# Packed column tiles in the modulation matvec, and expert tiles with paired weight splits, an earlier transpose of the first half and one y copy

## The chip, the cores and the metric

One core of a Trainium2 chip runs one layer of a streaming encoder. The metric is the device time of one execution in microseconds, the median over several. Engines are named PE (TensorE; PEld is its weight load), ACT (ScalarE), DVE (VectorE), POOL (GpSimd) and SP (SyncE). All arithmetic is fp32; the large products are split into a high and a low part in a rounded fp32 type (fp32r) and made of three matmuls.

## What is computed

1056 frames (1024 of a prompt, 32 of a sample) of width D = 1024 pass one layer:

```python
mod = silu(c) @ W_ada + b_ada          # (2, 6*1024), for two sequences
h = RMSNorm(x) * (1 + scale1) + shift1
# projection h @ W_in, 4 retention heads and 4 HGRN2 heads, chunkwise recurrences, gates
x = x + gate1 * mixer_out
h = RMSNorm(x) * (1 + scale2) + shift2
# top-1 group of 4, then top-2 experts of 4 inside it, 16 experts in all:
for e in range(16):
    hid = silu(h @ W_gate_e[e]) * (h @ W_up_e[e])
    y = y + combine[:, e:e+1] * (hid @ W_down_e[e])
x = x + gate2 * y                      # then a final RMSNorm
```

The matvec of the first line has only two rows (c of the prompt and of the sample), but reads W_ada of 1024 x 6144.

## The kernel before

Tokens lie in NT = 9 tiles of up to 128 frames, D in KD = 8 blocks of 128. The kernel is a row of phases with a barrier between them. Each phase is one program per engine, written out by hand; the order on an engine is the order of the code, and engines wait for one another on semaphores only.

**phase_condition.** It computes the first 2048 columns of mod (shift1, scale1) in four blocks b of 512 columns, 2 MB of weights each. SP loads W_ada into w_ada_in, which has two slots, and x into xt, which has three. PE multiplies a block at L247, with cT (silu(c) turned, two columns a block) as the stationary side and eight matmuls of 512 moving columns; each gives two rows in PSUM. DVE copies them into mod_row (L308). Between the blocks PE transposes the x tiles (L261) that ACT and DVE have normalised. At i == 7 sixteen small transposes (L253) turn mod_row into mod_col, DVE adds the bias (L312), and h is scaled with it for everything that follows.

**phase_mixers.** R = 4 rounds, each for one retention head and one HGRN2 head. SP brings 16 units of 512 KB per round through the four slots of raw: units 0 to 7 are of W_in, units 8 to 15 are of the other 4096 columns of W_ada, 1024 per round. A round begins with 12 turned pieces of the projection (L703 to L705) and goes on with steps i = 0 to 10, one token tile each. In a step PE does project (L729 to L731), one matvec `condition(v)` at L812 if 1 <= i <= 8 (2 x 128 outputs of one slot), scores (L744 to L766), turn_out (L824), retention_scores and mix. ACT makes the decays (L567, L571) from what it copied of PSUM (L621), k_dec (L644), squares and norms of the output (L595 to L604), and normed (L612). POOL makes the level products (L495) and refines the norm (L514). DVE has q_in (L905), the rotary products (up to L994) and in gated(i) the gates (L954), with the addition of b_ada to one eighth of ada_row (L949) before them. After its last step a round's ada_row goes to memory by a DMA that ACT issues (L683); L554 loads ACT's table of functions for the next round.

**phase_experts.** Each expert has one, two or more tiles of 128 gathered tokens, 25 tiles for 16 experts. `one(x)` loops over the extra tiles and then does the expert's last tile. Weights lie in CH = 12 chunks of 128 x 1024: gate and up in chunks 0 to 7, down in 8 to 11. There is one raw set (loaded one expert ahead by SP) and one split set, w_hi (ACT, L1613) and w_lo (DVE, L1664, w_lo = raw - w_hi). In the last tile of an expert both engines split the next expert's chunks as the PE has finished with each (semaphore used). PE in a tile: two halves of 24 matmuls (L1740 to L1742), turn_h(0) (L1750), turn_x (L1723: the eight transposes of the next tile's tokens), turn_h(1), then the down-projection into two banks ps_y (L1764 to L1766). ACT: x_high (L1619), silu (L1633), h_high (L1637), half of y (L1649); DVE: x_low (L1669), product (L1685), h_low (L1690), the other half of y (L1703). POOL issues its work in order: a copy of one column of token numbers (L1573), the indirect gather of the rows into the one buffer x_rows (L1577), and the store of y (L1598). A gather thus stands behind the store of the tile before it, and brings what turn_x of its own tile transposes, the tokens of the next tile:

```python
pool.wait_ge(xt_done, pool.snap(t + 1))
gather(column, pool.snap(t + 2))
pool.wait_ge(y0_done, pool.snap(t + (1 + PRIMED)))
pool.wait_ge(y1_done, pool.snap(t + (1 + PRIMED)))
pool.dma_start(s.y_scr[bass.ds(row, P), :], y[:, :]).then_inc(y_stored, 16)
```

At the start of each expert the engines read its plan (start row and number of extra tiles) into registers.

## Time and profile before

| | us |
|---|---|
| median of 3 runs (lowest, highest) | 1462.02 (1461.01, 1463.92) |
| the profiled execution | 1462.52 |
| its span, first to last instruction | 1460.9 |
| condition stage until mod_col (L312) | 55.2 |
| mixers | 83 to 717 |
| experts | 894 to 1396 |

Over the whole span the page gives PE 1201.8 us busy (82%), DVE 866.7 (59%), ACT 638.0 (44%) and POOL 216.6 (15%), at a mean granted clock of 0.92, and 147 GB/s. These are means over stages with different limits, so each stage is read by itself: in the table of stretches for its busy times, then in the timeline and the waits for what each engine waited for. A releaser in brackets is inferred from semaphores.

### The profile page before, as it was taken

How to read it: one execution, taken by the hardware profiler on the slowest of the kernel's cores; microseconds unless marked ns; L12 is line 12 of the kernel's file. 1: busy time of each engine (PE TensorE's matmuls, PEld its weight loads, DVE VectorE, ACT ScalarE, POOL GpSimd, SP SyncE). 2: the span in 40 equal slices, each digit the busy share in tenths (PEclk: the TensorE clock that was granted, in tenths of full speed). 3: DMA queues.
4: the chain of work that ended last, by engine and by line, in shares of the span. 5: the costliest groups of instructions: out<-in, count | busy, mean ns of one | idle time of the engine just before them, and what ended most of it. 6: DMA issues, size and time to landing. Idle time of an engine off the chain costs nothing. (4 is left out here: it accounts for less than half of the span.)

```text
span 1460.9 us, 25004 instructions
## 1 busy us (share of the span) xinstructions
PE 1201.8 (82%) x7899; PEld 971.0 (66%) x7900; DVE 866.7 (59%) x1812; ACT 638.0 (44%) x1250; POOL 216.6 (15%) x307
## 2 busy tenths in 40 slices
PE   6479998999899989999489972989899999899900
PEld 1178776977597768877368751777677777777800
DVE  2614883368526872488545666677755575557339
ACT  3333554444434453345422213466544465446224
POOL 0200220022102220122000113011111101011132
PEclk9779999999999999999699985999899999999965
DMA  7512212221222122320453315979966696766155
GB/s 281 166 44 80 63 55 64 74 64 55 62 67 73 55 59 60 88 80 16 161 142 117 120 52 185 336 259 322 318 222 213 216 327 198 278 230 230 58 193 209
DMA packets 201385, 215.29 MB, mean 147 GB/s; under 512 B 15368, under 2 KB 166464, under 8 KB 201024
## 3 DMA queue, kind: packets, MB, share of 16 engines
q1 hardware_dynamic: 179136, 174.40, 37.6%
q0 software_dynamic: 10064, 34.42, 6.4%
q10 hardware_dynamic: 12112, 5.41, 1.3%
q8 instruction: 56, 0.92, 0.3%
q14 instruction: 17, 0.14, 0.0%
HBM read 187.40 MB, written 26.79 MB: 147 GB/s over the span
## 5 line engine op out<-in xcount | busy, mean ns | idle before, releaser
L703 PE MATMUL mixers_ps_proj<-early_h_hi,mixers_w_hi 128*128 128x352 f32 x384 | 127.7, 333 | 32.6 <-POOL mixers_a_hg L482 27.6
L1740 PE MATMUL experts_ps_g<-experts_w_hi,experts_x_hi 128*128 128x512 f32 x384 | 150.5, 392 | 2.2 <-DVE experts_x_lo L1669 2.2
L1742 PE MATMUL experts_ps_g<-experts_w_hi,experts_x_lo 128*128 128x512 f32 x384 | 150.2, 391 | 0.0
L1741 PE MATMUL experts_ps_g<-experts_w_lo,experts_x_hi 128*128 128x512 f32 x384 | 150.2, 391 | 0.0
L1664 DVE TENSOR_TENSOR experts_w_lo<-all_raw,experts_w_hi 128x1024 fp32r<-128x1024 f32 x96 | 113.9, 1223 | 28.3 <-ACT experts_w_hi L1613 25.2
L495 POOL TENSOR_TENSOR mixers_k_lv<-mixers_decay,mixers_hk 128x1024 f32<-128x1024 f32 (+2 forms) x40 | 79.1, 1981 | 334.4 <-ACT mixers_decay L571 334.4
L729 PE MATMUL mixers_ps_proj<-mixers_w_hi,early_h_hi 128*128 128x512 f32 (+1 forms) x288 | 119.1, 413 | 9.9 <-DVE mixers_w_lo L856 9.9
L704 PE MATMUL mixers_ps_proj<-early_h_lo,mixers_w_hi 128*128 128x352 f32 x384 | 125.8, 328 | 0.0
L705 PE MATMUL mixers_ps_proj<-early_h_hi,mixers_w_lo 128*128 128x352 f32 x384 | 125.8, 328 | 0.0
L1664 DVE TENSOR_TENSOR experts_w_lo<-experts_raw_more,experts_w_hi 128x1024 fp32r<-128x1024 f32 x96 | 111.8, 1222 | 14.5 <-ACT experts_w_hi L1613 13.1
L731 PE MATMUL mixers_ps_proj<-mixers_w_hi,early_h_lo 128*128 128x512 f32 (+1 forms) x288 | 113.7, 395 | 0.0
L730 PE MATMUL mixers_ps_proj<-mixers_w_lo,early_h_hi 128*128 128x512 f32 (+1 forms) x288 | 113.4, 394 | 0.0
L1613 ACT ACTIVATE experts_w_hi<-all_raw 128x1024 fp32r<-128x1024 f32 x96 | 97.7, 1055 | 13.6 <-PE experts_ps_g L1742 11.0
L856 DVE TENSOR_TENSOR mixers_w_lo<-all_raw,mixers_w_hi 128x1024 fp32r<-128x1024 f32 x32 | 43.3, 1366 | 93.7 <-ACT mixers_w_hi L529 93.7
L703 PEld LDWEIGHTS mixers_ps_proj<-early_h_hi,mixers_w_hi 128*128 128x128 f32 x384 | 74.5, 194 | 34.4 <-POOL mixers_a_hg L482 27.8
L1613 ACT ACTIVATE experts_w_hi<-experts_raw_more 128x1024 fp32r<-128x1024 f32 x96 | 94.4, 1059 | 0.0
L1740 PEld LDWEIGHTS experts_ps_g<-experts_w_hi,experts_x_hi 128*128 128x128 f32 x384 | 72.6, 189 | 17.6 <-issue 2.6
L1741 PEld LDWEIGHTS experts_ps_g<-experts_w_lo,experts_x_hi 128*128 128x128 f32 x384 | 72.7, 189 | 15.1
L1742 PEld LDWEIGHTS experts_ps_g<-experts_w_hi,experts_x_lo 128*128 128x128 f32 x384 | 72.6, 189 | 15.2
L1764 PE MATMUL experts_ps_y<-experts_w_hi,experts_h_hi 128*128 128x512 f32 x192 | 80.8, 421 | 0.3
L1765 PE MATMUL experts_ps_y<-experts_w_lo,experts_h_hi 128*128 128x512 f32 x192 | 78.0, 406 | 0.0
L1274 PE MATMUL output_ps_o<-output_w_hi,output_o_hi 128*128 128x512 f32 (+1 forms) x144 | 61.7, 428 | 19.8 <-DVE output_o_lo L1304 19.8
(269 smaller groups left out, 2613.9 us busy)
## 6 DMA issues: line engine op xcount, KB each, us to landing
experts_raw_more<-in_W_down_e_dram SPq DMA_DIRECT2D x128, 256.0 KB
all_raw<-in_W_gate_e_dram SPq DMA_DIRECT2D x96, 256.0 KB, 5.9
all_raw<-in_W_up_e_dram SPq DMA_DIRECT2D x96, 256.0 KB, 6.6
all_raw<-in_W_in_dram SPq DMA_DIRECT2D x32, 512.0 KB, 4.2
all_raw<-in_W_ada_dram SPq DMA_DIRECT2D x32, 512.0 KB, 3.9
y_scratch<-experts_y POOLq DMA_DIRECT2D x24, 512.0 KB
condition_w_ada_in<-in_W_ada_dram SPq DMA_DIRECT2D x4, 2048.0 KB, 8.1
experts_raw_more<-in_W_gate_e_dram SPq DMA_DIRECT2D x32, 256.0 KB
```

The costliest lines, as they stand in the source:

```text
L703: pe.matmul(out, whi, xhi, start=(k == 0), stop=False)
L704: pe.matmul(out, whi, xlo, start=False, stop=False)
L705: last = pe.matmul(out, wlo, xhi, start=False, stop=(k == KD - 1))
L729: pe.matmul(out, xhi, whi, start=(k == 0), stop=False)
L730: pe.matmul(out, xhi, wlo, start=False, stop=False)
L731: last = pe.matmul(out, xlo, whi, start=False, stop=(k == KD - 1))
L1613: act.activation(w_hi[:, c], raw[c], ACT.Copy).then_inc(hi_done, 1)
L1664: dve.tensor_tensor(w_lo[:, c], raw[c], f32(w_hi[:, c]), ALU.subtract).then_inc(lo_done, 1)
L1740: pe.matmul(out, x_hi[:, k, :], w_hi[:, c, at], start=(k == 0), stop=False)
L1741: pe.matmul(out, x_hi[:, k, :], w_lo[:, c, at], start=False, stop=False)
L1742: ins = pe.matmul(out, x_lo[:, k, :], w_hi[:, c, at], start=False, stop=(k == KD - 1))
L1764: pe.matmul(ps_y[m][:, :], h_hi[:, f, :], w_hi[:, 8 + f, at], start=(f == 0), stop=False)
```

## The change

There are three edits.

First, the matvec. cT is widened from 2 to 32 columns, 30 of them zero. Each matmul of 512 columns becomes four of 128 columns that write partitions 0, 32, 64 and 96 of one PSUM region, each with its 32 stationary columns on a quarter of the array's columns. mod_row is then 128 partitions wide, and four full transposes replace the sixteen small ones. In the mixers the same form takes four slots of raw in one go, at i = 2 and i = 5, in place of one slot in each of eight steps. The bias load becomes four DMAs, the store of ada_row four DMAs as well, and L949 happens for i = 0 and 3.

Second, the order in an expert tile: turn_h(0) stands inside the second half, turn_h(1) after the first quarter of the down-projection; ACT and DVE are ordered to match.

Third, the splits are of two chunks each, and ACT copies all of y.

```diff
@@ phase_condition @@
-        mod_row = sb("mod_row", [2, 4, 512])
+        mod_row = sb("mod_row", [P, 4, P])
...
-                        last = pe.matmul(ps_ada[b % 2][0:2, :], s.cT[:, k, :], w_ada[:, b % 2, k, :],
-                                         start=(k == 0), stop=(k == KD - 1))
+                        for q in range(4):
+                            last = pe.matmul(ps_ada[b % 2][32 * q:32 * q + 32, 0:P], s.cT[:, k, :],
+                                             w_ada[:, b % 2, k, q * P:(q + 1) * P],
+                                             start=(k == 0), stop=(k == KD - 1))
...
-                    for j in range(16):
-                        last = pe.transpose(ps_mod[:, 2 * j:2 * j + 2],
-                                            mod_row[:, j // 4, (j % 4) * P:(j % 4 + 1) * P], ident[0:2, 0:2])
+                    for b in range(4):
+                        last = pe.transpose(ps_mod[:, b * P:(b + 1) * P], mod_row[:, b, :], ident)
...
+            dve.memset(s.cT[:, :, :], 0.0).then_inc(cleared, 1)
             dve.wait_ge(cols_t, 1)
-            dve.tensor_copy(s.cT[:, :, :], ps_col[:, 0:16].rearrange("p (s k) -> p k s", s=2)).then_inc(cols_done, 1)
+            dve.wait_ge(cleared, 1)
+            dve.tensor_copy(s.cT[:, :, 0:2], ps_col[:, 0:16].rearrange("p (s k) -> p k s", s=2)).then_inc(cols_done, 1)
@@ phase_mixers, SyncE @@
-                    sp.wait_ge(ada_done, sp.snap(g * 8 + (u - 3 + PRIMED)))
+                    sp.wait_ge(ada_done, sp.snap(g * 2 + PRIMED))
...
-                    sp.wait_ge(ada_done, sp.snap(g * 8 + (u - 11 + PRIMED)))
+                    sp.wait_ge(ada_done, sp.snap(g * 2 + (1 + PRIMED)))
...
-                    sp.dma_start(ada_bias[:, :], a["b_ada"][0:1, bass.ds(at, D)].broadcast_to([2, D]))\
-                      .then_inc(bias_in, 16)
+                    for q in range(4):
+                        sp.dma_start(ada_bias[32 * q:32 * q + 32], bias[:, bass.ds(head, 1), q]
+                                     .rearrange("o r b n -> (o r) b n").broadcast_to([32, 2, P])).then_inc(bias_in, 16)
@@ phase_mixers, ScalarE @@
-                        act.dma_start(s.mod_scr[:, bass.ds(act.snap(g * D), D)], ada_row[:, :]).then_inc(ada_out, 16)
+                        for q in range(4):
+                            act.dma_start(row[:, bass.ds(n["round"], 1), q].rearrange("s r b n -> s (r b) n"),
+                                          ada_row[32 * q:32 * q + 2]).then_inc(ada_out, 16)
@@ phase_mixers, TensorE @@
-                def condition(v):
-                    u = 8 + v
-                    pe.wait_ge(out_done, n[9] + max(v - 1, 0))
-                    pe.wait_ge(raw_in[u % 4], n[64] + 16 * (u // 4 + 1))
+                def condition(b):
+                    pe.wait_ge(out_done, n[9] + 3 * b)
+                    for q in range(4):
+                        pe.wait_ge(raw_in[q], n[64] + 16 * (b + 3))
                     for k in range(KD):
-                        last = pe.matmul(ps_ot[0:2, 2 + v % 2, :], s.cT[:, k, :], raw[:, u % 4, k, :],
-                                         start=(k == 0), stop=(k == KD - 1))
+                        for q in range(4):
+                            last = pe.matmul(ps_ot[32 * q:32 * q + 32, 2 + b, :], s.cT[:, k, :], raw[:, q, k, :],
+                                             start=(k == 0), stop=(k == KD - 1))
...
-                    if 1 <= i <= 8:
-                        condition(i - 1)
+                    if i in (2, 5):
+                        condition(i // 5)
@@ phase_mixers, VectorE @@
-                    if i < 8:
+                    if i in (0, 3):
...
-                        last = dve.tensor_tensor(ada_row[:, at], ps_ot[0:2, 2 + i % 2, :], ada_bias[:, at], ALU.add)
+                        last = dve.tensor_tensor(ada_row[:, i // 3], ps_ot[:, 2 + i // 3, :], ada_bias[:, i // 3], ALU.add)
@@ phase_experts, GpSimd @@
-                pool.wait_ge(y0_done, pool.snap(t + (1 + PRIMED)))
-                pool.wait_ge(y1_done, pool.snap(t + (1 + PRIMED)))
+                pool.wait_ge(y_done, pool.snap(t + (1 + PRIMED)))
@@ phase_experts, ScalarE @@
-                act.activation(w_hi[:, c], raw[c], ACT.Copy).then_inc(hi_done, 1)
+                act.activation(w_hi[:, 2 * p:2 * p + 2], raw_pair[p], ACT.Copy).then_inc(hi_done, 1)
...
-                act.activation(y[:, 0:512], ps_y[0][:, :], ACT.Copy).then_inc(y0_done, 1)
+                act.activation(y[:, :], ps_y.rearrange("p m n -> p (m n)"), ACT.Copy).then_inc(y_done, 1)
@@ phase_experts, VectorE (its split likewise in pairs) @@
-                some(6, 9)
-                dve.wait_ge(used, dve.snap(t * CH + CH))
-                dve.wait_ge(y_stored, dve.snap(t * 16 + 16))
-                dve.tensor_copy(y[:, 512:1024], ps_y[1][:, :]).then_inc(y1_done, 1)
-                some(9, CH)
+                pair(3)
+                pair(4)
+                pair(5)
@@ phase_experts, TensorE @@
+                        if half == 1 and k == 4:
+                            turn_h(0)
...
-                turn_h(0)
                 turn_x(t)
-                turn_h(1)
...
                 for f in range(KF):
+                    if f == 1:
+                        turn_h(1)

```

PE in the condition stage, the first block of W_ada and the tile after it, before and then after. ps_ada0 is the first of two PSUM banks for mod, ps_x0 and ps_x1 hold the turned x tile; 2x512 is a matmul with two stationary and 512 moving columns, 32x128 one with 32 and 128.

```order
L247 MATMUL condition_ps_ada0<-condition_w_ada_in,early_cT 2x512 [waits condition_w_in0,condition_cols_done]
L247 MATMUL condition_ps_ada0<-condition_w_ada_in,early_cT 2x512 x7
L261 MATMUL condition_ps_x0<-all_consts_sb,condition_xt 128x128 [waits condition_xn_done]
L261 MATMUL condition_ps_x0<-all_consts_sb,condition_xt 128x128 x3
L261 MATMUL condition_ps_x1<-all_consts_sb,condition_xt 128x128 x4
```

```order
L248 MATMUL condition_ps_ada0<-condition_w_ada_in,early_cT 32x128 [waits condition_w_in0,condition_cols_done]
L248 MATMUL condition_ps_ada0<-condition_w_ada_in,early_cT 32x128 x31
L262 MATMUL condition_ps_x0<-all_consts_sb,condition_xt 128x128 [waits condition_xn_done]
L262 MATMUL condition_ps_x0<-all_consts_sb,condition_xt 128x128 x3
L262 MATMUL condition_ps_x1<-all_consts_sb,condition_xt 128x128 x4
```

The blocks keep their places between the x tiles; eight matmuls have become 32.

ACT at the end of an expert's last tile, from the second h_high on, before and then after. REGISTER_ALU and ISA rows compute addresses and wait; raw_in3 to raw_in5 say that chunks 6 to 11 of the next expert have arrived.

```order
L1637 ACTIVATE experts_h_hi<-experts_ps_h1 128x256 [waits experts_ht_done]
L1612 REGISTER_ALU [waits experts_raw_in3]
L1613 ACTIVATE experts_w_hi<-experts_raw_more 128x1024 [waits experts_used]
L1613 ACTIVATE experts_w_hi<-experts_raw_more 128x1024 [waits experts_used,experts_raw_in3]
L1612 REGISTER_ALU [waits experts_raw_in4]
L1613 ACTIVATE experts_w_hi<-experts_raw_more 128x1024 [waits experts_used]
L1647 REGISTER_ALU
L1648 ISA [waits experts_used]
L1649 ACTIVATE experts_y<-experts_ps_y0 128x512 [waits experts_y_stored]
```

```order
L1644 ACTIVATE experts_h_hi<-experts_ps_h1 128x256 [waits experts_ht_done]
L1621 ACTIVATE experts_w_hi<-experts_raw_more 128x2048 [waits experts_used,experts_raw_in3]
L1620 REGISTER_ALU [waits experts_raw_in4]
L1621 ACTIVATE experts_w_hi<-experts_raw_more 128x2048 [waits experts_used]
L1656 REGISTER_ALU
L1657 ISA [waits experts_used]
L1658 ACTIVATE experts_y<-experts_ps_y 128x1024 [waits experts_y_stored]
L1621 ACTIVATE experts_w_hi<-experts_raw_more 128x2048 [waits experts_used,experts_raw_in5]
```

Before the y copy three chunks were split, three behind it (two of these are not shown); now it is two pairs and one pair, and the copy is twice as wide.

DVE in the same place, before and then after; ps_x0 and ps_x1 hold the next tile's tokens turned.

```order
L1690 TENSOR_TENSOR experts_h_lo<-experts_ps_h1,experts_h_hi 128x256 [waits experts_hhi_done]
L1663 REGISTER_ALU
L1664 TENSOR_TENSOR experts_w_lo<-experts_raw_more,experts_w_hi 128x1024 [waits experts_hi_done]
...
L1701 ISA
L1702 ISA [waits experts_used]
L1703 COPY experts_y<-experts_ps_y1 128x512 [waits experts_y_stored]
```

```order
L1699 TENSOR_TENSOR experts_h_lo<-experts_ps_h1,experts_h_hi 128x256 [waits experts_hhi_done]
L1678 REGISTER_ALU
L1679 TENSOR_TENSOR experts_x_lo<-experts_ps_x0,experts_x_hi 128x512 [waits experts_xhi_done]
...
L1672 REGISTER_ALU
L1673 TENSOR_TENSOR experts_w_lo<-experts_raw_more,experts_w_hi 128x2048 [waits experts_hi_done]
```

The y copy is gone from DVE, the second h_low stands ahead of x_low, and each subtraction covers two chunks; the other two of the last three pairs follow with nothing between them.

## Rows read from the trace of the kernel before

**Rows 1.** Stretches: us, then PE, PEld, DVE, ACT, POOL, clock, DMA, GB/s

```profile
0.00:55.20 55.20, 40.46 (x153) 13.99 (x154) 16.93 (x41) 21.45 (x42) 0.22 (x5) 1.00 0.83 290
83.00:717.00 634.00, 577.26 (x5036) 477.36 (x5035) 365.02 (x1021) 279.73 (x718) 108.52 (x184) 0.97 0.22 65
894.00:1396.00 502.00, 446.72 (x2024) 367.55 (x2024) 307.69 (x362) 259.88 (x363) 56.78 (x76) 0.95 0.74 246
```

**Rows 2.** Timeline, PE, condition stage: start, us, line, shapes, count, [idle before]

```profile
12.10 9.11 PE L247 MATMUL condition_ps_ada<-condition_w_ada_in,early_cT 128*2 128x512 f32 x16 [4.82 <-DMA condition_w_ada_in<-in_W_ada_dram]
33.54 7.03 PE L247 MATMUL condition_ps_ada<-condition_w_ada_in,early_cT 128*2 128x512 f32 x16
```

**Rows 3.** Stretch table: two neighbours of 2 us in the condition stage

```profile
18.00:20.00 2.00, 2.00 (x6) 0.42 (x5) 0.00 (x0) 0.00 (x0) 0.00 (x0) 1.00 1.02 409
20.00:22.00 2.00, 2.00 (x11) 0.94 (x9) 0.75 (x2) 0.00 (x0) 0.00 (x0) 1.00 0.04 14
```

**Rows 4.** Timeline, PE, mixers, from the first matvec of a round to the score tiles

```profile
142.24 1.91 PE L812 MATMUL mixers_ps_ot<-all_raw,early_cT 128*2 128x128 f32 x16
...
144.65 0.52 PE L758 MATMUL mixers_ps_lv<-mixers_q_lv,mixers_k_lv 128*32 128x32 f32 x34
```

**Rows 5.** Timeline, ACT, POOL and DVE: one step of the mixers, in time order

```profile
155.82 0.49 ACT L621 ACTIVATE mixers_turned<-mixers_ps_tr 128x384 f32<-128x384 f32 x1
...
158.65 2.37 POOL L495 TENSOR_TENSOR mixers_k_lv<-mixers_decay,mixers_hk 128x1024 f32<-128x1024 f32 x1 [3.37 <-ACT mixers_decay L571]
...
160.02 1.15 DVE L905 TENSOR_TENSOR mixers_q_in<-mixers_decay,mixers_hq 128x128 f32<-128x128 f32 x1
...
163.41 0.40 ACT L644 ACTIVATE mixers_k_dec<-mixers_rot,mixers_kd_col 128x128 f32<-128x128 f32 x1 [3.13 <-DVE mixers_rot L994]
...
167.30 0.49 ACT L621 ACTIVATE mixers_turned<-mixers_ps_tr 128x384 f32<-128x384 f32 x1
```

**Rows 6.** Waits in the mixers, PE: engine, line, releaser: us, times, longest

```profile
PE mixers_ps_ot L824 <- ACT mixers_normed L612: 28.4, 32, 2.8
```

**Rows 7.** Timeline, ACT's queue, at the end of a mixers round

```profile
246.51 0.51 ACTq L683 DMA_DIRECT2D mod_scratch<-mixers_ada_row  x1
```

**Rows 8.** Waits in the experts, PE

```profile
PE experts_ps_x L1723 <- DMA experts_x_rows<-h_scratch,experts_index: 56.3, 20, 20.3
```

**Rows 9.** Timeline, all engines: from one tile's y copy to the next one's

```profile
1176.33 0.60 ACT L1649 ACTIVATE experts_y<-experts_ps_y 128x512 f32<-128x512 f32 x1 [1.60 <-PE experts_ps_y L1766]
1177.86 0.57 POOL L1598 DMA_DIRECT2D y_scratch<-experts_y  x1 [13.80 <-DVE experts_y L1703]
1177.91 3.50 DVE L1664 TENSOR_TENSOR experts_w_lo<-experts_raw_more,experts_w_hi 128x1024 fp32r<-128x1024 f32 x3 [0.87 <-ACT experts_w_hi L1613]
1181.49 0.18 POOL L1573 COPY experts_index<-experts_lists 128x1 int32 x1 [3.06 <-issue]
1182.49 0.97 POOL L1577 DMA_INDIRECT experts_x_rows<-h_scratch,experts_index  x1 [0.82 <-POOL experts_index L1573]
1190.27 1.79 PE L1723 MATMUL experts_ps_x<-all_consts_sb,experts_x_rows 128*128 128x128 f32 x8 [2.96 <-DMA experts_x_rows<-h_scratch,experts_index]
1198.83 0.60 ACT L1649 ACTIVATE experts_y<-experts_ps_y 128x512 f32<-128x512 f32 x1 [2.53 <-PE experts_ps_y L1766]
```

**Rows 10.** Timeline, DVE and POOL: a gather beside two subtractions; another tile's index copy

```profile
999.45 2.36 DVE L1664 TENSOR_TENSOR experts_w_lo<-all_raw,experts_w_hi 128x1024 fp32r<-128x1024 f32 x2 [0.56 <-ACT experts_w_hi L1613]
999.75 1.77 POOL L1577 DMA_INDIRECT experts_x_rows<-h_scratch,experts_index  x1 [0.82 <-DMA y_scratch<-experts_y]
...
1160.86 1.03 POOL L1573 COPY experts_index<-experts_lists 128x1 int32 x1 [0.51 <-issue]
```

**Rows 11.** Timeline, PE and ACT, one tile; and stretch table, another tile

```profile
1250.42 1.09 PE L1723 MATMUL experts_ps_x<-all_consts_sb,experts_x_rows 128*128 128x128 f32 x8 [2.47 <-DMA experts_x_rows<-h_scratch,experts_index]
...
1257.35 0.60 ACT L1649 ACTIVATE experts_y<-experts_ps_y 128x512 f32<-128x512 f32 x1 [1.60 <-PE experts_ps_y L1766]
...
1191.00:1193.50 2.50, 2.50 (x10) 2.27 (x10) 0.78 (x2) 1.41 (x4) 0.00 (x0) 0.50 1.10 348
```

128 lines of the change are left out of this document (66 added, 62 removed).

## The prediction

> **What bounds the kernel now.** I read the table of stretches first, since the edits lie in three stages [rows 1], and then in each stage the timeline and the waits, to see what the last wait is for.
>
> Condition stage: PE is busy 40.46 of 55.2 us, DMA has a share of 0.83. The four blocks of W_ada cost PE 9.11 us (the first, at the start) and 7.03 us each after that [rows 2]. DMA runs at 409 GB/s and share 1.02 in one stretch and at 0.04 in the next [rows 3]: the two slots of w_ada_in are full and PE has not emptied one. So PE is the bound, by way of the slots.
>
> Mixers: PE is busy 91% of the time, but a step is not paced by it. From one copy of PSUM to the next (ACT L621) it takes 11.48 us, by way of POOL L495, DVE L905 and rotary, ACT k_dec L644, the squares and norms [rows 5]; at the end of that chain PE waits at L824, 32 times, 28.4 us in all [rows 6]. PE has slack of 0.9 us per step.
>
> Experts: PE waits for nothing but gathered tokens, 56.3 us in 20 waits; the first, 20.3 us, is the stage's start, so 19 waits have 36.0 us [rows 8]. The chain, counted from the y copy's start Y = 1176.33: POOL's store at Y+1.5, index copy at Y+5.2, gather Y+6.2 to Y+7.1, landed and turned from Y+13.9, next y copy at 1198.83 [rows 9]. POOL's order fixes the period: no gather before the y store, no y store before the tile's end. Work of PE, ACT or DVE that ends inside the chain's time is free; a delay of y, of the index copy or of the gather is paid in full.
>
> **Part one, the matvec in the condition stage.** Per block 16 records of 512 columns become 64 of 128 columns, in four column tiles. In the mixers a record of 128 columns takes 1.91/16 = 119 ns alone; the score matmuls at L758, which are 32 stationary columns each in different column tiles, start 34 in at most 0.52 us, 15 ns each for 32 columns [rows 4]. If four tiles run side by side, a block is 64 x 119/4 = 1.9 us (twice that in the first). PE loses 30.2 - 9.5 = 20.7 us, which would put the end at 34.5. DMA does not allow it: it needed 0.83 x 55.2 = 45.8 us at the mean share, 44.9 us at 1.02 [rows 1, 3]. So the next bound is DMA, at about 45 us: **-10.3 us**. Bounds: -8 if the loads come off the queue with gaps as before the first block, -12 if some of those bytes belong to the mixers. Four full transposes in place of sixteen small ones, and the memset, lie beside loads: nothing.
>
> Of that price the Trainium skill speaks otherwise: "TensorE: Matmul & The Clock Gate", Part 3, says that a weight load overlaps running matmuls only where the row group differs, and column tiles share theirs. The row is against it (L758 is such a case, and 15 ns each leaves no room for unhidden loads). By the rule the 64 records would take up to 64 x 119 ns = 7.6 us, the gain here would be nothing, and the sum 10 us higher.
>
> **Part two, the matvec in the mixers.** Eight steps of 1.91 us become two of the same 1.9 us: 11.5 us less of PE work per round, 46 in four. What ends a step is the chain above, so in seven of eight steps PE just waits longer at L824. It counts only in the step i = 1, where no chain is yet running: the matvec starts at 142.24 and the scores follow it only at about 144.1 [rows 4]; of 1.91 us I take 1.45 as gained, since rotary's products, which the scores need, may come up to 0.5 us later than the matvec's old start; 4 x 1.45 = -5.8, and 0.2 per round for L949 at a loss of one step, -0.8. Steps 2 and 5 now hold 1.9 as each did before: no change. Against it, ada_row goes out in four DMAs instead of one, issued by ACT at 0.51 us each [rows 7], and behind them on ACT are the table load L554 and everything of the next round: 3 x 0.51 = 1.5 us in each of four rounds, of which PE's slack hides 0.6 over all: +5.4. The three more bias DMAs are SP's, far ahead of use: nothing. SP's waits on whole groups delay units 12 to 15, DMA share 0.22 [rows 1] hides it. Sum **-1.2 us** (-5 to +4).
>
> **Part three, the y copy.** ACT takes 0.60 us for 512 columns [rows 9] and 0.49 for 384 [rows 5]: 0.86 ns a column, so 1024 take 1.04. The longer of the two copies before is at least the 0.60, and its end lets the store go; I take DVE's as 0.1 longer than ACT's: +0.33 per tile that waits for a gather, in 19 tiles **+6.3 us**; it is contained in every figure of part four and not added again. DVE, which loses its copy, was not late.
>
> **Part four, the pairs.** L1664 is 1.17 us for one chunk (3.50/3) [rows 9], so a pair is 2.3 us. What it does to POOL is the crux. In [rows 10] the gather's issue starts at 999.75 inside a subtraction begun at 999.45, and takes 1.77 us, to 1001.52; in [rows 9] with DVE idle it takes 0.97. The first subtraction ends at 1000.6, and 0.9 us later the issue is done: it waited for the end of the running instruction, then ran in the gap and beside the second. So GpSimd's read waits for the end of a running DVE instruction with two inputs in SBUF, and with pairs the instruction is twice as long. After the change, in an expert's last tile: lo(4) Y+0.3 to 2.6, lo(5) Y+2.95 to 5.2; index copy wanted at Y+5.5, gather 1 us later. Where the next expert has several tiles (8 of 15 transitions) DVE is idle by then: +0.3 each, +2.4. Where it has one tile (7), its own splits follow: lo(0) Y+5.2 to 7.45, lo(1) Y+8.0 to 10.3. In 3 of these the index copy comes just ahead of lo(0) and the gather alone waits for its end: 8.35 against 7.7, with the y copy +0.8 each. In 4 the index copy waits to 7.45 and the gather, wanted at 8.3, for lo(1): 10.3 + 0.9 = 11.2 against 7.1 [rows 9], where other transitions stood up to 0.5 later before: +3.8 each. In 8 tiles that are no transition, POOL's index copy met a single subtraction and took 1.03 us, not 0.18 [rows 9, 10]; now DVE's first pair begins later, since ACT must have done two chunks, and the copy passes ahead of it: 0.85 less, 0.33 more for y, and PE's wait, where it is shorter than that, sets the limit: -0.3 each, -2.4. Sum: 2.4 + 2.4 + 15.2 - 2.4 = **+17.6**.
>
> Longer waits also cost clock. After 2.96 us of waiting the granted clock is 0.50 [rows 9, 11], that is 1.2 GHz, and gather to y copy took 8.56 us; after 2.47 us [rows 11] it took 6.93, so a fall costs 1.6 us. Waits now between 2.2 and 2.5 pass there: about three more falls, **+4.8**. Experts in all +22.4.
>
> By another page, "SBUF — State Buffer", section "SBUF: two separate sides", the port that DVE and GpSimd share is an exclusive lock held for a whole instruction, by whichever began first. By it the 4 + 3 cases are as I have them; a shared bandwidth would leave the gather's 0.8 us unchanged and drop 15 us. The row (done 0.9 us after the first subtraction's end) is for the lock.
>
> **Part five, the order of turn_h.** PE's one wait of weight in the stage is that of [rows 8], so earlier transposes gain nothing; ACT gets to y with pairs 3 and 4 done just at Y. If these came 0.5 us late, 19 tiles would pay 10 us: kept as upper bound.
>
> **The sum.** -10.3 - 1.2 + 22.4 = +10.9 us. Against the median 1462.0 that is 1472.9, I say **1473**; the profiled execution, 1462.5 with a span of 1460.9, is 0.5 above the median, so its like would be 1473.4.
>
> **Rivals.** (a) *POOL is not held by pairs*: the experts lose only the y copy, 6.3, and up to three falls of clock, 4.8: -10.3 - 1.2 + 6.3 = -5.2, so **1457** to 1462. For it: index copies are ready near the borders of subtractions, where half a us decides. Against: [rows 10]. (b) *PE bounds the mixers after all*: it ends faster, by 24 matvecs of 1.91 us gone, -46, with the condition stage's -10.3 and the experts' +22.4: **1428**. It holds from the point at which PE's wait at L824 is zero. For: PE busy 91% [rows 1]. Against: [rows 6]. (c) *The plan's read waits as well*: POOL reads the expert's plan between the y store and the index copy, in the gap from Y+2.1 to Y+5.2 [rows 9]. If that read is held until the end of lo(4) or lo(5), the index copy moves by up to 2.3 us in 15 transitions, +35: **1508**; this decides from the point at which the read meets a running pair, and in [rows 9] it stood beside three subtractions with no visible trace. (d) *Column tiles don't run side by side*: no gain in the condition stage, **1483**. (e) *The clock falls in the mixers' longer waits* (0.7 + 1.84 = 2.5 us, at the border seen above): up to 0.7 us in each of 24 steps, +0 to +16, **1481** in the middle.
>
> **Chances.** Forecast with its own range of 1464 to 1490, (d) and (e) in it: 0.58. (a): 0.24, half of it within 0.2%. (b) and what else gives much: 0.08. (c): 0.10. The range 1452 to 1494 leaves out (b) and (c), 0.18. A measurement can tell about 0.2% or 3 us of this kernel from no change. Faster by more: 0.12 + 0.08 = 0.20. Within: 0.12 from (a), 0.06 from a forecast that is too high = 0.18. Slower: 0.62.
>
> **What would show it.** Right: mod_col at about 45 us, with L248 blocks of 2 us; L824 waits longer in the mixers and as many steps of 11.4 us; the y copy 1.04 us; gathers of 2 to 3 us where a pair is running; PE's wait for x_rows grown from 56 to about 75 us. Wrong: if the gather's issue stays at 1 to 1.8 us, rival (a); if steps of the mixers fall below 11 us, (b); if the gap between y store and index copy grows, (c); if L248 blocks take 7 us, (d).

## The result and the profile after the change

The changed kernel takes 1481.5 us, the median of four runs (1478.9 to 1487.2), against 1461.5 us before (1460.6 to 1463.9): 1.0139 times as long, with a 95% interval of 1.0107 to 1.0172. The forecast was 1473 us, slower, in a range of 1452 to 1494. The direction and the range held; the loss is 20 us by the medians where 10.9 was the sum, and the terms of that sum were off in opposite directions (see the table). The profiled execution of after is the fastest of its four, 1478.94 us with a span of 1477.3, so the two traces explain 16.4 us of it.

The stretches of the changed kernel, which answer [rows 1] (us; PE, PEld, DVE, ACT, POOL busy; granted clock, DMA share, GB/s):

```profile
0.00:46.30 46.30, 21.81 (x333) 17.89 (x334) 15.62 (x42) 21.32 (x42) 0.22 (x5) 0.93 0.94 334
74.00:717.00 643.00, 553.60 (x5036) 470.30 (x5036) 364.92 (x997) 279.72 (x718) 108.87 (x184) 0.93 0.24 65
894.00:1413.00 519.00, 451.64 (x2024) 367.64 (x2024) 283.34 (x242) 264.24 (x267) 54.09 (x76) 0.94 0.71 238
```

The condition stage is 8.9 us shorter, with half the PE work and a DMA share of 0.94 for 0.83. The mixers have 24 us less PE work and are longer all the same, at a clock of 0.93 for 0.97. The experts are longer with PE hardly busier. I cut the span at four events that both traces have, and compare with the forecast:

| stretch | before | after | measured | forecast |
|---|---|---|---|---|
| start to mod_col (DVE L312, now L315) | 55.2 | 46.3 | -8.9 | -10.3 |
| to the first copy of PSUM (ACT L621, now L625) | 89.5 | 88.4 | -1.1 | |
| first to last of these 32 copies | 550.3 | 561.5 | +11.2 | |
| last copy to the first y copy | 235.9 | 234.6 | -1.3 | |
| (the three together, the mixers' term) | | | +8.8 | -1.2 |
| first to last y copy, 24 of them | 460.5 | 477.8 | +17.3 | +22.4 |
| to the end | 69.5 | 68.7 | -0.8 | 0 |

**Condition stage.** PE timeline, three of the four blocks:

```profile
12.29 3.64 PE L248 MATMUL condition_ps_ada<-condition_w_ada_in,early_cT 128*32 128x128 f32 x64 [4.80 <-DMA condition_w_ada_in<-in_W_ada_dram]
29.35 3.64 PE L248 MATMUL condition_ps_ada<-condition_w_ada_in,early_cT 128*32 128x128 f32 x64 [2.02 <-DMA condition_w_ada_in<-in_W_ada_dram]
37.30 1.95 PE L248 MATMUL condition_ps_ada<-condition_w_ada_in,early_cT 128*32 128x128 f32 x64 [1.21 <-DMA condition_w_ada_in<-in_W_ada_dram]
```

Where [rows 2] had 9.11 and 7.03 us there are 3.64 and 1.95 (the second block took 1.96), and now each block waits for its weights: DMA is the bound. The third block stands behind a wait of 2.02 us, runs at a granted clock of 0.50 and takes 3.64 too, which costs nothing, since the next one waits for DMA again. The prediction weighed a rule of the Trainium skill ("TensorE: Matmul & The Clock Gate", Part 3: Packing small matmuls), that a weight load overlaps running matmuls only where the row group differs. By it a block would have taken up to 7.6 us; these rows are against it.

**Mixers.** PE's wait at the end of a step, the row that answers [rows 6], and then the end of the first round: ACT's queue and table load, and PE's waits.

```profile
PE mixers_ps_ot L832 <- ACT mixers_normed L616: 59.0, 31, 2.8
```

```profile
237.03 1.33 ACTq L655 DMA_DIRECT2D ut_state_ret_sample_dram<-mixers_s_sample  x1
238.45 0.40 ACTq L655 DMA_DIRECT2D t_state_hgrn_sample_dram<-mixers_s_sample  x1
239.01 1.70 ACTq L689 DMA_DIRECT2D mod_scratch<-mixers_ada_row  x4
241.24 1.28 ACT L558 ACT_TABLE_LOAD   x1 [8.01 <-PE mixers_ps_proj L712]
...
243.40 0.43 PE L710 MATMUL mixers_ps_proj<-early_h_hi,mixers_w_hi 128*128 128x352 f32 x1 [2.95 <-ACT mixers_hk L559]
```

The stretch behind that wait:

```profile
246.00:249.00 3.00, 3.00 (x14) 3.00 (x14) 0.00 (x0) 0.00 (x0) 0.00 (x0) 0.64 0.00 0
```

The waits at L832 doubled, from 28.4 to 59.0 us, and no step became shorter: that part is as forecast. The 28 steps together even took 3.1 us more, 2.1 of it in the first step of each round (11.7 to 11.9 us for 11.2 to 11.4). Most of the loss lies between the rounds. The distance from the last copy of a round to the first of the next was 77.9, 78.0 and 77.5 us and is 81.9, 79.5 and 80.1 (+8.1). The four issues take 1.70 us where [rows 7] had 0.51 for one (1.47 for 0.26 in the two other rounds, so 1.2 us more each time). The table load follows, PE waits 2.95 us for ACT (0.1 before at this place; 2.26 at the third boundary), and then the granted clock is 0.64 in 3 us. Not all of the delay is of the four issues. The issue at L655 ahead of them took 1.33 us here for 0.42 before, and it comes 1.0 to 1.4 us later behind the last copy, in a stretch of 23 us with a mean granted clock of 0.78 where there was 0.85. That is not the change's alone: with the mixers of before, the execution of the run on the y copy below had 0.78 there too.

**Experts.** All engines, from one y copy to the next, a transition into an expert with one tile; it answers [rows 9] and [rows 10].

```profile
990.99 1.03 ACT L1658 ACTIVATE experts_y<-experts_ps_y 128x1024 f32<-128x1024 f32 x1 [0.23 <-PE experts_ps_y L1776]
992.88 0.57 POOL L1606 DMA_DIRECT2D y_scratch<-experts_y  x1 [15.02 <-ACT experts_y L1658]
993.85 2.29 DVE L1673 TENSOR_TENSOR experts_w_lo<-experts_raw_more,experts_w_hi 128x2048 fp32r<-128x2048 f32 x1 [0.37 <-ACT experts_w_hi L1621]
996.38 0.18 POOL L1582 COPY experts_index<-experts_lists 128x1 int32 x1 [2.94 <-issue]
997.07 2.29 DVE L1673 TENSOR_TENSOR experts_w_lo<-all_raw,experts_w_hi 128x2048 fp32r<-128x2048 f32 x1 [0.93 <-issue]
997.39 2.83 POOL L1586 DMA_INDIRECT experts_x_rows<-h_scratch,experts_index  x1 [0.82 <-POOL experts_index L1582]
...
1006.15 0.48 PE L1731 MATMUL experts_ps_x<-all_consts_sb,experts_x_rows 128*128 128x128 f32 x1 [3.18 <-DMA experts_x_rows<-h_scratch,experts_index]
...
1014.59 1.03 ACT L1658 ACTIVATE experts_y<-experts_ps_y 128x1024 f32<-128x1024 f32 x1 [0.21 <-PE experts_ps_y L1776]
```

The y copy takes 1.03 us (1.04 forecast), and the y store starts 1.9 us behind the y copy's start for 1.5. The gather is issued at 997.39 inside the pair that runs from 997.07 to 999.36 and is done at 1000.22, 0.86 us after its end: held until the pair's end. There are six such gathers, of 2.42 to 2.83 us. But the pair comes at 6.1 us behind the y copy's start, not 5.2, so the index copy passes ahead of it and isn't held by it; the step with +3.8 in four tiles is wrong.

The index copy itself stands at 5.4 to 6.0 us in 12 of 15 transitions, 5.60 in the mean for 4.93 before. Between the y store and the index copy GpSimd reads the plan into registers, three loads in a row at a transition. Rival (c) was that a running pair holds them. Here are these loads and one of DVE's, in the transition above (ns of the shortest, median and longest of a row, then its start in us):

```profile
L1547 POOLq TENSOR_LOAD <-all_plan x1: 303/303/303, 993.2 to 993.2; - x1
L1548 POOLq TENSOR_LOAD <-all_plan x1: 469/469/469, 993.9 to 993.9; - x1
L1547 DVEq TENSOR_LOAD <-all_plan x1: 1058/1058/1058, 994.2 to 994.2; - x1
L1595 POOLq TENSOR_LOAD <-all_plan x1: 965/965/965, 994.8 to 994.8; - x1
```

GpSimd's second load begins with the pair of 993.85 to 996.14 and ends 1.8 us before that pair's end, and the third ends inside it too. Over the 15 transitions 28 of the 45 loads end inside a running pair, 14 of them with 1.5 us or more of it to come. So a pair does not hold the plan's read, and rival (c) is refuted. What differs is their length: 1.95 us for the three in the mean, 1.60 before, and the rest of the way from the y store to the index copy is 1.78 us in both. With the y store 0.33 later that is the 0.67. GpSimd's register loads in the stage took 1.13 us in the mean where another engine's register load ran beside them (19 of 53) and 0.30 where none did; before, 0.87 (12) and 0.39. Why more of them meet now was not tested.

From turn_x to the y copy it takes 8.4 us or more in 11 tiles (8.3 or more in 7 before), behind waits of 2.5 to 3.5 us; the mean granted clock there is 0.80 to 0.82, and 1.00 in the others. PE's wait for tokens grew from 56.3 to 61.8 us, not to the 75 that the prediction named as a sign, in part because PE now waits for DVE's product on the way there:

```profile
PE experts_ps_x L1731 <- DMA experts_x_rows<-h_scratch,experts_index: 61.8, 15, 20.5
PE experts_ps_h L1744 <- DVE experts_hid L1694: 6.7, 8, 1.1
```

The 17.3 us in parts, each tile's distance from y copy to y copy against the same tile before: the six transitions with a held gather are 9.1 us longer, the eight others behind which PE waits are 12.9 us longer (7.8 before turn_x, 5.1 in the stretch behind it, where three of the four new falls of the clock lie), and the nine tiles without a wait are 4.7 us shorter. So the larger part lies where no pair holds the gather.

### The profile page after: what moved, and what is told of

Same layout as the page of the kernel before. It is cut to its first block and busy times, and to the rows that moved or that the text cites. A ratio compares the mean times of both kernels' runs of the same rounds, so it can differ in the third digit from the quotient of the medians.

```text
span 1477.3 us, 24630 instructions
## 1 busy us (share of the span) xinstructions
PE 1162.9 (79%) x8079; PEld 966.4 (65%) x8080; DVE 840.9 (57%) x1669; ACT 642.4 (43%) x1154; POOL 214.3 (15%) x307
## 5 line engine op out<-in xcount | busy, mean ns | idle before, releaser
L1673 DVE TENSOR_TENSOR experts_w_lo<-all_raw,experts_w_hi 128x2048 fp32r<-128x2048 f32 x48 | 109.7, 2288 | 65.6 <-ACT experts_w_hi L1621 57.8
L736 PE MATMUL mixers_ps_proj<-mixers_w_hi,early_h_hi 128*128 128x512 f32 (+1 forms) x288 | 127.7, 444 | 9.9 <-DVE mixers_w_lo L864 9.9
L737 PE MATMUL mixers_ps_proj<-mixers_w_lo,early_h_hi 128*128 128x512 f32 (+1 forms) x288 | 120.7, 419 | 0.0
L738 PE MATMUL mixers_ps_proj<-mixers_w_hi,early_h_lo 128*128 128x512 f32 (+1 forms) x288 | 120.5, 418 | 0.0
L1673 DVE TENSOR_TENSOR experts_w_lo<-experts_raw_more,experts_w_hi 128x2048 fp32r<-128x2048 f32 x48 | 108.5, 2289 | 8.7 <-ACT experts_w_hi L1621 7.7
L1621 ACT ACTIVATE experts_w_hi<-all_raw 128x2048 fp32r<-128x2048 f32 x48 | 91.6, 1911 | 11.4 <-PE experts_ps_g L1760 11.3
L1621 ACT ACTIVATE experts_w_hi<-experts_raw_more 128x2048 fp32r<-128x2048 f32 x48 | 89.8, 1908 | 0.0
L1774 PE MATMUL experts_ps_y<-experts_w_hi,experts_h_hi 128*128 128x512 f32 x192 | 84.6, 440 | 0.0
L1731 PE MATMUL experts_ps_x<-all_consts_sb,experts_x_rows 128*128 128x128 f32 x200 | 34.1, 326 | 61.8 <-DMA experts_x_rows<-h_scratch,experts_index 61.8
## 6 DMA issues: line engine op xcount, KB each, us to landing
condition_w_ada_in<-in_W_ada_dram SPq DMA_DIRECT2D x4, 2048.0 KB, 11.2
```

Source lines behind the costliest of these rows:

```text
L736: pe.matmul(out, xhi, whi, start=(k == 0), stop=False)
L737: pe.matmul(out, xhi, wlo, start=False, stop=False)
L738: last = pe.matmul(out, xlo, whi, start=False, stop=(k == KD - 1))
L1621: act.activation(w_hi[:, 2 * p:2 * p + 2], raw_pair[p], ACT.Copy).then_inc(hi_done, 1)
L1673: dve.tensor_tensor(w_lo[:, 2 * p:2 * p + 2], raw_pair[p], f32(w_hi[:, 2 * p:2 * p + 2]), ALU.subtract).then_inc(lo_done, 1)
L1774: pe.matmul(ps_y[:, m, :], h_hi[:, f, :], w_hi[:, 8 + f, at], start=(f == 0), stop=False)
```

## Experiments

The runs of the kernel before lie between 1452 and 1475 us on the other chips, so I read the ratios and, for the mechanism, the distances between events in the traces. The chip was another in some groups; what is compared across groups is given as ratios to before.

**The matvec alone, and the expert stage alone.** The first is the changed kernel with phase_experts of before, the second the kernel before with phase_experts of after.

```diff
 # only_matvec: phase_condition and phase_mixers of after, phase_experts of before
 # only_experts: phase_condition and phase_mixers of before, phase_experts of after
```

> The packed matvec in both stages, with the expert stage of before. Theory, from the two traces: mod_col comes 8.9 us earlier (46.3 for 55.2), and the mixers give all of it back at their round boundaries and in their steps (the copies of PSUM at ACT stand 11.2 us further apart from the first to the last round), so the time is 1461 to 1464, no change. Rival (my forecast's own terms): -10.3 - 1.2, that is 1450 to 1452, and what the mixers lost in the changed kernel was of that one execution.

> The kernel before with only the expert stage changed. Theory: the stage is 17 to 20 us longer, as between the two traces (last y copy 17.25 us later), whatever stands ahead of it: 1479 to 1482. Forecast's term: +22.4, 1484. Rival (the stages influence each other, as by the granted clock): under 1472.

The matvec alone gave 1.0006 (0.9959 to 1.0052), no change that can be told. Its first to last copy in the mixers takes 560.5 us, with the changed kernel's 561.5: the 8.9 us are gained and given back. The experts alone gave 1.0175 (1.0103 to 1.0246), with 481.4 us from first to last y copy; the 1485 us are over the expected 1479 to 1482. The parts add up within these intervals, and the experts carry the loss.

**Only the condition stage packed.**

```diff
-        ps_ot[32 * q:32 * q + 32, 2 + b, :], s.cT[:, k, :], raw[:, q, k, :]   # after, i in (2, 5)
+        ps_ot[0:2, 2 + v % 2, :], s.cT[:, k, 0:2], raw[:, u % 4, k, :]        # as before, i = 1 to 8
```

> The packed matvec in the condition stage alone; mixers and experts as before. Theory: the stage ends 8.9 us earlier and nothing downstream uses it up, since the mixers' slack is untouched: 1452 to 1454, and the mixers' copies of PSUM keep their 550.3 us from the first to the last. Rival: the mixers' loads, which start earlier relative to their use, or the clock, eat it: 1458 or more.

It gave 0.9952 (0.9922 to 0.9981), 1455.1 us for 1459.8, and its mixers take 551.0 us, as those of before. So the gain survives when the mixers' matvec is left alone. 4.7 us is under the 8.9 of the trace (mod_col was at 47.5 here), but clear of zero, and the interval (2.8 to 11.4 us) holds both.

**The mixers' store on another queue.** In the changed kernel SP issues the four DMAs of ada_row at the end of its own round; ACT issues none.

```diff
+                sp.wait_ge(ada_read, sp.snap(g * 1 + (1 + PRIMED)))
+                for q in range(4):
+                    sp.dma_start(row[:, bass.ds(at, 1), q]..., ada_row[32 * q:32 * q + 2]).then_inc(ada_out, 16)
...
-                        for q in range(4):
-                            act.dma_start(row[:, bass.ds(n["round"], 1), q]..., ada_row[32 * q:32 * q + 2])
```

> The changed kernel, with the four DMAs that store ada_row issued by SP in place of ACT. Theory (ACT's issues stand between a round and the table load of the next, PE waits up to 2.95 us and the clock falls): the distances over the round boundaries, 81.9, 79.5 and 80.1 us, go back to 77.5 to 78.5, PE's wait for ACT hk goes, and the mixers take 6 to 8 us less. Rival (the boundaries are long for another cause, since in the kernel with only the y copy changed two of them also took 80.7 and 79.4): they stay at 79 to 82.

The distances over the boundaries are 77.1, 77.0 and 78.4 us; first to last copy is 551.0 us, 10.5 less, and the ratio to before falls to 1.0065 (1.0037 to 1.0093). ACT's table load and PE's wait in this kernel, at the first boundary:

```profile
238.77 1.28 ACT L565 ACT_TABLE_LOAD   x1 [6.06 <-issue]
...
240.93 0.43 PE L712 MATMUL mixers_ps_proj<-early_h_hi,mixers_w_hi 128*128 128x352 f32 x1 [1.11 <-ACT mixers_hk L566]
```

The wait is 1.11 for 2.95 us, although the issue of the state's store took 1.50 us here as well. One execution alone would not carry this: with the mixers of before, the execution of the next experiment had boundaries of 78.0, 80.7 and 79.4 us. But all traces of this page agree. The three boundaries together take 233.3 to 238.1 us in the six kernels with the mixers of before, 241.5 to 242.6 in the six with the changed mixers, and 232.6 and 231.9 in the two with SP's stores. So the four issues on ACT's queue are the loss at the boundaries. How much of it is the issues and how much the clock that falls behind PE's wait is not parted: the table load comes 4.3 us earlier over the three boundaries than in the changed kernel, of the 9.0 us that they are shorter.

**The y copy alone, and the y copy undone.** only_y is the kernel before with ACT copying 1024 columns. y_halves is the changed kernel with DVE's half back, between pairs 3 and 4.

```diff
-                act.activation(y[:, 0:512], ps_y[0][:, :], ACT.Copy).then_inc(y0_done, 1)
+                act.activation(y[:, :], ps_y.rearrange("p m n -> p (m n)"), ACT.Copy).then_inc(y0_done, 1)
```

> The kernel before with one edit: ACT copies all 1024 columns of y, the splits stay one chunk each and the order stays. Forecast's terms: +0.33 us in 19 tiles and up to three more falls of the clock at 1.6 us: +6.3 to +11, 1468 to 1473. Rival, that the y copy is nothing and the pairs are all of the loss: 1461 to 1464. Rival, that the copy is most of it by way of the clock: 1475 or more.

> The changed kernel, with the y copy shared by ACT (512 columns) and DVE (512) again, pairs and order kept. DVE's half stands between its pairs 3 and 4. Theory: the store goes 0.33 us earlier in 14 waiting tiles, -4.6, and some falls of the clock go, -2 to -6: 1472 to 1478. Rival (DVE is too late for its half, since pair 3 takes 2.3 us): the store goes later, and the time is 1481 or more.

The copy alone costs 1.0064 (1.003 to 1.0097), some 9 us; from first to last y copy it is 463.7 us, 3.2 more than before, and the rest of this execution's loss lies in the mixers, which it didn't touch (554.4 for 550.3). By the trace's part the forecast's +6.3 is high, the ratio holds it (4 to 14 us); the runs don't settle it. Undone in the changed kernel it gives nothing that can be told: 1.0107 (1.0064 to 1.0151) for 1.0139, and 478.8 us for 477.8. The store does go 0.33 us earlier, as the index copies that nothing holds show, at 2.61 us behind the y copy's start for 2.94. In the 15 transitions the index copy comes 0.26 us earlier in the mean (5.34 for 5.60), which would be 4 us over the stage; two tiles of 9.6 and 9.7 us from turn_x on, behind waits of 3.6 and 3.2 us, take that back in the profiled execution. The interval holds the expected gain and none, and the median of 1480 us lies between theory and rival.

**DVE in single chunks.**

```diff
-                dve.tensor_tensor(w_lo[:, 2 * p:2 * p + 2], raw_pair[p], f32(w_hi[:, 2 * p:2 * p + 2]),
-                                  ALU.subtract).then_inc(lo_done, 1)
+                for c in (2 * p, 2 * p + 1):
+                    last = dve.tensor_tensor(w_lo[:, c], raw[c], f32(w_hi[:, c]), ALU.subtract)
+                last.then_inc(lo_done, 1)
```

> The changed kernel, with DVE's subtractions one chunk each again (ACT's copies stay pairs). Theory (GpSimd's reads, the plan's among them, wait for the end of the running subtraction): the gathers of 2.4 to 2.9 us in six transitions become 0.97 to 1.8, the index copy stands at 4.5 to 5.5 us behind the y copy's start instead of 5.3 to 6.0, and PE's waits for tokens after the first fall from 41 to under 36 us; with fewer falls of the clock the time is 5 to 12 us under the changed kernel's, 1466 to 1475. Rival (the loss comes from ACT's pairs or the y copy): gathers and waits as they are, 1479 to 1483.

GpSimd and DVE in one of the transitions:

```profile
998.86 2.36 DVE L1674 TENSOR_TENSOR experts_w_lo<-experts_raw_more,experts_w_hi 128x1024 fp32r<-128x1024 f32 x2 [0.23 <-ACT experts_w_hi L1621]
1001.78 0.18 POOL L1582 COPY experts_index<-experts_lists 128x1 int32 x1 [3.32 <-issue]
1002.78 1.31 POOL L1586 DMA_INDIRECT experts_x_rows<-h_scratch,experts_index  x1 [0.82 <-POOL experts_index L1582]
...
1002.02 2.36 DVE L1674 TENSOR_TENSOR experts_w_lo<-all_raw,experts_w_hi 128x1024 fp32r<-128x1024 f32 x2 [0.80 <-issue]
```

The gather is held only to the end of the first of the two subtractions (1002.02 + 1.17 = 1003.2, done 0.9 later at 1004.1). The seven gathers beside a subtraction take 1.3 to 1.9 us, where six took 2.4 to 2.8: the length of a hold follows the length of the instruction. That half of the theory holds. The other half failed: the index copies did not come earlier (5.61 us in the mean for 5.60), although a border between two subtractions now lies at 4.0 us; that is the plan's read again, which no subtraction holds. The clock still falls 11 times, and the stage takes 477.8 us as in the changed kernel, in the slowest of this kernel's six executions. The ratio is 1.0088 (1.0055 to 1.0121), some 7 us under that of the changed kernel with intervals that overlap, and the 1477 us lie above the expected 1466 to 1475. Since the stage shows no gain, what the long holds cost in all stays open.

**More work for PE in the waits.**

```diff
+                pe.wait_ge(y_done, pe.snap(t + PRIMED))
+                for k in range(8):
+                    pe.transpose(ps_y[:, 0, 0:P], ident, ident)
                 turn_x(t)
-                pe.wait_ge(y_done, pe.snap(t + PRIMED))
```

> The changed kernel with eight more transposes on PE, into the y region, ahead of turn_x in each of 25 tiles (work that nobody reads): PE waits 1.1 us less for the tokens and no data comes earlier. Theory (the granted clock falls behind waits over about 2.4 us and each fall costs 1.6 us): all waits are under 2.4, of 12 falls none or one is left, -18, against 1.1 us in each of the 10 tiles that didn't wait, +11: 1472 to 1476, and from turn_x to the y copy 6.9 us everywhere. Rival (what takes 8.5 us behind a wait is not the clock but work that comes late): as many tiles of 8.5 us, 1490 or more.

1.0131 (1.0082 to 1.0181). The waits fell to 1.4 to 3.1 us, but nine tiles still took 8.4 us or more from turn_x on, some behind waits of 2.27, 2.35 and 2.36 us, while others with 2.36 and 2.40 took 6.96 and 6.97. The stage is 10.2 us longer; the tiles that did not wait take 18.6 us each for 17.75. The 1486 us are far from the expected 1472 to 1476. So 2.4 us is no border: in this range the length of the wait alone doesn't decide whether the clock falls. The rival is refuted all the same: the mean granted clock from turn_x to the y copy is 0.69 to 0.81 in these nine tiles and 1.00 in all others, and PE's matmuls behind such a wait take 0.63 us for 0.40. It is the clock that takes the time; what decides its fall stays open.

**The store of y off GpSimd.** This tests the chain directly, on both kernels. ACT issues the store behind the y copy, and GpSimd has only gathers.

```diff
+                start = act.value_load(s.plan[0:1, bass.ds(x, 1)], min_val=0, max_val=SLOTS)
+                row = act.snap(start + j * P, min_val=0, max_val=SLOTS)
+                act.wait_ge(y_done, act.snap(t + (1 + PRIMED)))
+                act.dma_start(s.y_scr[bass.ds(row, P), :], y[:, :]).then_inc(y_stored, 16)
...
-                pool.wait_ge(y_done, pool.snap(t + (1 + PRIMED)))
-                pool.dma_start(s.y_scr[bass.ds(row, P), :], y[:, :]).then_inc(y_stored, 16)
```

> The kernel before, with the store of y issued by ACT right behind the two y copies (ACT reads the store's row from the plan), so that GpSimd has nothing between one gather and the next but the wait for turn_x. Theory (the tile's period in the experts is set by GpSimd's order: no gather before the y store): gathers start soon after turn_x, 6.9 us before the y copy, PE's waits of 36 us after the first fall to under 5, no fall of the clock behind them, period 18 us: the stage from first to last y copy falls from 460 to 415 to 425 us and the time to 1415 to 1428. Rival (the landing of a gather, among weight loads at a DMA share of 0.74, is the limit): waits over 20 us stay, 1440 or more.

> The changed kernel with the same edit. Theory (pairs and the wide y copy cost only by way of the gather): with gathers off the path the stage is as long as that of the kernel before with this edit, within 3 us, or shorter by 0.3 us a tile, since tiles that don't wait took 17.75 us here and 18.05 there; the time is that of it within 5 us plus nothing: 1413 to 1430. Rival (pairs and the wide copy cost by themselves): still 15 to 20 us over it.

The kernel before goes to 1440.8 us, 0.9857 (0.9816 to 0.9898); the changed one to 1417.3 us, 0.970 (0.9669 to 0.9731). In both, PE waits for tokens at the stage's start alone. The theory's wait is gone, but the kernel before missed the expected 1415 to 1428 and the stage of 415 to 425 us: it took 442.8. Its waits in the experts, the kernel before with the edit and then the changed one:

```profile
PE experts_ps_x L1721 <- DMA experts_x_rows<-h_scratch,experts_index: 20.3, 1, 20.3
PE experts_ps_h L1748 <- DVE experts_hid L1683: 16.9, 7, 2.4
```

```profile
PE experts_ps_x L1729 <- DMA experts_x_rows<-h_scratch,experts_index: 19.5, 1, 19.5
PE experts_ps_h L1742 <- DVE experts_hid L1692: 7.4, 7, 2.0
```

So GpSimd's order was what set the period. But it did not end with both stages at the same length, which is what the theory for the changed kernel had; its 1417.3 us lie in the expected range for another reason. With the gather off the path the changed expert stage is 24 us shorter (418.9 us for 442.8), where with it it was 17 longer. In the kernel before, seven tiles wait 2.4 us each at turn_h for DVE's product, which stands behind three splits, and in six of them the clock falls behind it: from turn_x to the y copy it takes 9.8 us in the one tile without a fall, 11.2 to 11.5 in the six, and 7.2 to 7.4 elsewhere. With turn_h(0) inside the second half and product(0) behind one pair, that distance is 6.9 us in 23 of 24 tiles. That the new order does this, and not the pairs or the wide copy, is argued from where the wait lies; the three were not tried apart here. Over the stretch from 930 to 1349 us the two stand like this:

```profile
930.00:1349.00 419.00, 400.57 (x1820) 327.02 (x1819) 275.03 (x324) 233.49 (x323) 28.56 (x43) 0.98 0.80 265
```

```profile
930.00:1349.00 419.00, 411.59 (x1934) 338.27 (x1932) 256.49 (x225) 240.10 (x247) 49.97 (x44) 1.00 0.78 265
```

GpSimd is still held by pairs, more than ever, and it costs nothing. Its index copy and gather in the changed kernel with the edit:

```profile
1000.46 1.98 POOL L1582 COPY experts_index<-experts_lists 128x1 int32 x1 [14.82 <-PE experts_ps_x L1729]
1003.23 0.97 POOL L1586 DMA_INDIRECT experts_x_rows<-h_scratch,experts_index  x1 [0.79 <-POOL experts_index L1582]
```

**Two kernels faster than both.** best is the kernel before with the condition stage's packing and ACT's store of y; best_two is the changed kernel with ACT's store of y and SP's store of ada_row, both edits as above.

```diff
 # best: phase_condition of after, mixers of before with cT[:, k, 0:2], experts of before, y stored by ACT
 # best_two: all of after, ada_row stored by SP, y stored by ACT
```

> The kernel before with two edits: the packed matvec in the condition stage alone, and the store of y issued by ACT. Theory: both gains add, -8 and -35 to -45: 1405 to 1420, below both kernels. Rival (the condition stage's gain is lost in the mixers, or the y store's in the experts' loads): 1430 or more.

> The changed kernel with two queues changed: the store of y issued by ACT, the stores of ada_row by SP. Theory (the change's own edits pay in both stages once no wait on a queue eats them): the mixers lose the 9 to 10 us that the second move gave in the changed kernel, the experts keep 419 us from first to last y copy: 1404 to 1411. Rival (the moves disturb each other or the gain in the mixers was chance): 1414 or more.

best gave 1430.6 us, 0.9804 (0.9773 to 0.9835). That is above its expected range and in the rival's, but not for the rival's reason: the two gains do add, only the y store's was worth 20 us and not 35. best_two gave 1413.6 us, 0.9638 (0.958 to 0.9695), just above its expected range. This is not told apart from the changed kernel with ACT's store alone (0.970). Its mixers took 552.9 us for 560.3, a little less gain than expected, and the stage of the experts 429.9 for 418.9 in the profiled execution, which was the slowest of its four (1409.0 to 1420.2). PE waited 13.5 us for DVE's product there, in seven tiles, for 7.4. Why is open.

## Why the forecast was right in sign, and where its sum was off

The total came near by some luck. The mixers' term was 10.0 us too low, outside its own bounds of -5 to +4, and the experts' 5.1 us too high.

**The condition stage** was right in mechanism and size: blocks of 1.95 and 3.64 us for the 1.9 and 3.8 worked out (11.2 us for the four, not 9.5, since the third ran at the lower clock), the bound handed on to DMA at 46.3 us for about 45.

**The mixers' steps** were right in the main: 30.6 us more of waiting at the step's end and no shorter step. PE busy at 91% was no sign of a bound; rival (b) is refuted. Nothing was said of the 3.1 us that the steps gained in length.

**The mixers' boundaries** are the term that was mis-sized: +5.4 forecast for ACT's three more issues, of a net -1.2, and +8.8 measured for the net. Three more issues took 1.2 us more at each boundary for the 1.5 worked out, so the count was right. What failed is what lay behind: "PE's slack hides 0.6 over all". At two of three boundaries PE now waits for ACT, 2.95 and 2.26 us, where it waited for less than 0.4 us before, and the clock falls behind the first of these waits. The move of the four issues to SP took 10.5 us off the stretch from first to last copy. The gain of 5.8 us in step i = 1 was over-sized too: the first copy came 1.1 us earlier, and the next step took 11.7 us where it had taken 11.2, so some 0.6 us a round was left.

**The experts** were right in sign and place, and in the mechanism of the held gather, with a wrong split. Forecast: three gathers +0.8, four +3.8, eight transitions +0.3, three falls of the clock +4.8, eight other tiles -2.4. Measured: six gathers are done 1.3 to 2.5 us later behind the y copy's start (9.1 to 9.7 us for 7.1 to 7.7), the index copy stands 0.3 to 1.2 later in seven of the nine others and 0.3 and 0.4 earlier in two, there are four falls more, and nine tiles that don't wait are 4.7 us shorter together. The steps that failed are the start of pair 0 (5.9 to 6.5 us, not 5.2), that the index copy is held by it in 4 tiles, and the +0.3 for a transition in which no gather is held: the eight of them behind which PE waits lost 12.9 us together. There the index copy comes later because the y store does (0.33 us) and because GpSimd's reads of the plan take longer (1.95 us for 1.60), and three of the four new falls of the clock lie there. Why the reads take longer, beyond that more of them run beside another engine's, stays open. **Rival (c)**, that a running pair holds these reads, is refuted: most of them end inside a running pair.

**Rival (a)**, that pairs don't hold GpSimd, is refuted by the six gathers and by the run with single chunks. **Rival (d)**, that column tiles don't run side by side, by the blocks of 1.95 us. **Rival (e)**, a fall of the clock in the steps of the mixers, came about at a small price: in the steps from 153 to 214 us the mean granted clock is 0.94, where it was 1.00 in the like steps before, and all 28 steps are 3.1 us longer at most by it, not the 8 of its middle.

**Part five** was right for this kernel and wrong as a statement on the edit: the new order was worth nothing only because the gather came later than everything that it mends. PE's 6.7 us of waiting for the product show that the new order even had a wait of its own. With the gather off the path, order, pairs and wide copy together are worth 24 us.

Of the 20 us by the medians the traces leave 3.6 unexplained; the four runs of the changed kernel spread over 8 us, and its slower ones were not profiled.

## What to carry to other kernels

Before costing an edit in a pipeline, find the longest loop through the queues that run in order, and cost the edit by what it does to the entries of that loop; an engine's busy share doesn't tell. Here the loop ran through GpSimd, which was busy for 11% of the stage, and edits meant to relieve the other engines made the kernel slower, by delaying entries of that loop. Moving one store to another queue freed the loop, and the same edits were then worth 24 us in this stage.

Count DMA issues as work of the engine that issues them, above all where its next instruction starts a new phase: taking four issues a round off that queue gave 10 us back in the mixers.

## What the runs showed of the hardware

- Four column tiles of 32 stationary columns ran side by side in fp32 with all 128 rows in use: 64 records of 128 columns in 1.95 us, 30 ns each, where one alone took 119.
- GpSimd's indirect gather, begun 0.3 to 0.7 us into a DVE subtraction with both inputs in SBUF, ended 0.84 to 0.9 us after the subtraction's end, with 1.17 us instructions as with 2.29 us ones. A one-column copy on GpSimd took 1.98 us beside a pair and 0.18 alone.
- GpSimd's register loads from SBUF were not held by such a subtraction: 28 of 45 ended inside one. Alone they took 0.30 us in the mean, beside another engine's register load 1.13.
- The clock fell behind PE waits of 2.27 and 2.35 us, and kept its level behind 2.85, 3.26 and 3.58 us (from turn_x to the y copy 6.96, 6.97 and 6.96). Behind waits of 2.38 to 2.43 us it fell in six of seven tiles in the kernel before with ACT's store, and in three of seven in best. The length of a wait between 2.2 and 3.6 us did not decide it.
- The issue of a state's store on ACT's queue took 0.35 to 0.6 us in most cases and up to 2.04 us in others, with either form of the mixers, for no reason that the traces show.
